# First block's norms from its feature-major x, first two strips in halves, PSUM banks numbered by the begin of a job, six gates inside later products

**Trace summary.** One profiled execution on the slowest core, in us unless ns is written; L12 is line 12 of the kernel. 1 busy time (PEld: TensorE's weight loads), 2 busy tenths in 40 slices (PEclk: granted clock), 3 DMA queues, 4 the chain that ended last, 5 costly groups with the idle time before them and its releaser, 6 DMA issues.

```text
span 616.9 us, 10661 instructions; the slowest of 8 cores (611.4 to 616.9 us)
## 1 busy us (share of the span) xinstructions
PE 588.0 (95%) x3948; PEld 556.4 (90%) x3948; DVE 477.8 (77%) x770; ACT 396.0 (64%) x613; POOL 35.8 (6%) x117
## 2 busy tenths in 40 slices
PE   3699999999999999999999999999999999999993
PEld 3589699898898897889999999999999999999993
DVE  4387899999999999997999988877666666654523
ACT  5568898898998977869555664565454454444410
POOL 4201011011001001100000000000000000000000
PEclk9889999999999999999999999999999999999998
DMA  8947521321232000144486586654765655535502
GB/s 229 289 152 259 167 70 68 88 93 68 69 111 70 0 2 1 69 138 141 134 237 204 143 274 203 192 182 137 215 193 175 179 191 178 177 132 171 181 1 70
DMA packets 28562, 87.18 MB, mean 141 GB/s; under 512 B 3424, under 2 KB 9952, under 8 KB 28384
## 3 DMA queue, kind: packets, MB, share of 16 engines
q1 hardware_dynamic: 27648, 85.23, 44.0%
q10 hardware_dynamic: 864, 1.28, 0.8%
HBM read 85.26 MB, written 1.24 MB: 140 GB/s over the span
## 4 chain that ended last, share of the span: by engine, by line
PE 64%; DVE 17%; ACT 7%; issue 6%; DMA 4%; SPq 1%; DVEq 0%; ACTq 0%
PE ps L345 58%; PE ps L388 6%; DVE ring L701 4%; DMA wraw<-dw 3%; ACT ring L467 2%; DVE ic L758 2%; DVE a L858 1%; DVE ra L819 1%; DVE ra_odd L819 1%; DVE ic L801 1%; DMA wraw<-dt 1%; DVE xl L709 1%; DVE tb L739 1%; SPq L247 1%; DVE ic L771 1%
## 5 line engine op out<-in xcount | busy, mean ns | idle before, releaser
L345 PE MATMUL ps<-xh,ring 128*128 128x414 f32 (+2 forms) x1296 | 302.1, 325 | 13.2 <-DVE xl L709 11.0
L345 PEld LDWEIGHTS ps<-xh,ring 128*128 128x128 f32 x1296 | 220.3, 190 | 19.7 <-issue 15.5
L345 PE MATMUL ps<-xl,ring 128*128 128x414 f32 (+2 forms) x720 | 204.8, 315 | 0.0
L701 DVE TENSOR_TENSOR ring<-wraw,ring 128x1024 fp32r<-128x1024 f32 x124 | 149.8, 1218 | 20.7 <-ACT ring L467 20.6
L345 PE MATMUL ps<-yh,ring 128*128 128x264 f32 x848 | 156.0, 284 | 0.1
L467 ACT ACTIVATE ring<-wraw 128x1024 fp32r<-128x1024 f32 x124 | 128.4, 1049 | 15.3 <-DMA wraw<-dw 15.2
L345 PEld LDWEIGHTS ps<-yh,ring 128*128 128x128 f32 x848 | 131.7, 188 | 0.3 <-issue 0.2
L345 PEld LDWEIGHTS ps<-xl,ring 128*128 128x128 f32 x720 | 127.6, 190 | 3.3 <-issue 3.1
L345 PE MATMUL ps<-yl,ring 128*128 128x264 f32 x424 | 120.1, 283 | 0.0
L758 DVE SCALAR_TENSOR_TENSOR ic<-tb,cst,ic 128x414 f32<-128x414 f32 x120 | 77.6, 647 | 5.7
L345 PEld LDWEIGHTS ps<-yl,ring 128*128 128x128 f32 x424 | 79.9, 188 | 0.0
(11 more groups left out here) (128 smaller groups left out, 534.8 us busy)
## 6 DMA issues: line engine op xcount, KB each, us to landing
wraw<-dw SPq DMA_DIRECT2D x123, 512.0 KB, 4.4
wraw<-dt SPq DMA_DIRECT2D x20, 512.0 KB, 4.7
x<-dx SPq DMA_DIRECT2D x39, 207.0 KB, 4.0
gw<-dgw SPq DMA_DIRECT2D x1, 1024.0 KB, 10.2
dy<-ra SPq DMA_DIRECT2D x4, 132.0 KB, 2.3
dy<-ra ACTq DMA_DIRECT2D x4, 132.0 KB, 2.7
wraw<-dw ACTq DMA_DIRECT2D x1, 512.0 KB, 5.6
x<-dx ACTq DMA_DIRECT2D x1, 207.0 KB, 7.3
```

The source lines that it names most:

```text
L345: mm = nc.tensor.matmul(out, wt[:, c * P:(c + 1) * P], v, start=(first and q == 0), stop=(last and q == 2))
L701: V.tensor_tensor(lo, wraw[:, r % RAW, :], hi.bitcast(f32), SUB).then_inc(raw_used[r % RAW], 1)
```

**Old kernel.**

| | before |
|---|---|
| time, median of 3 runs | 617.68 us (617.42 to 618.09) |
| time of the profiled execution | 619.06 us |
| span of its slowest core (core 4) | 616.9 us |
| spans of the 8 cores | 611.4 to 616.9 us |
| mean granted TensorE clock by core | 0.989 to 0.993 |
| busy: PE, DVE, ACT, POOL | 588.0, 477.8, 396.0, 35.8 us |
| chain that ended last | PE 64%, DVE 17%, ACT 7%, issue 6%, DMA 4% |

**Reference program.**

```python
xn = rmsnorm(x, norm1_g)
x_a, x_b, g_a, g_b = split(xn @ w_in)              # 1024 wide each
c_a = causal_conv4(x_a)
r, i = sigmoid(c_a @ w_r + b_r), sigmoid(c_a @ w_i + b_i)   # 8 heads of 128
a = exp(8 * r * log_sigmoid(lam))
h = scan(a, sqrt(1 - a*a) * i * c_a)               # RG-LRU over the tokens
y_b = (multi_window_mean(x_b) - x_b) @ pool_w * pool_scale
x = x + (sigmoid(g_a) * (h @ w_br_a) + sigmoid(g_b) * (y_b @ w_br_b)) @ w_out
x = x + (silu(g) * u) @ w_down                     # g, u = split(rmsnorm(x, norm2_g) @ w_gu)
y = rmsnorm(x, final_g)
```

**Modification.**

- Block 0 no longer loads its token-major copy. ScalarE squares the eight feature-major tiles of x (`x_square`), VectorE adds them (`x_sum`), and four one-column matmuls (job "c1") sum over the partitions; root and reciprocal follow as before, and "n1" spreads them. "c1" and "n1" run inside ("xa", 2), ahead of its steps 3 and 6.
- The first two strips are loaded and split in halves, and ("xa", 0) and ("xa", 1) advance together over the eight steps (`project_two`). 20 matmuls on a constant tile run ahead of them.
- Block 1's token-major tiles load early, into parts of `ra_odd` and `ic` that are not yet in use.
- A gate pair is "gr" and "gi" of one head. Before, every fourth pair ran inside the projection that opens the next four. Now pairs 0 to 3 stand between ("xa", 4) and ("xa", 6), and six run inside later products than before: 10 in ("xa", 12), 11 in ("xa", 13), 34 in ("xa", 36), 35 in ("xa", 37), 38 and 39 in ("ga", 0).
- Banks go round by the order in which jobs begin (BANK), not end (JOB).
- ("ga", 4) and ("ga", 5) are drained between the last scans.

```diff
 ...
 MIXER = (("ga", 0, KT), *((s, k, k + 1) for k in range(KT) for s in ("gb", "xb")), ("a", 0, AHEAD), ("y", 0, KT), ("a", AHEAD, KT), ("b", 0, KT), ("o", 0, KT))
 
 
-def pe_order():
-    out = [("xa", 0), ("xa", 1), ("n1", 0), ("xa", 2), ("xa", 3)]
-    for p in range(1, QUADS + 1):
-        for n in range(4 * p - 4, 4 * p):
-            out += [("gr", n), ("gi", n)]
+INSIDE = {2: {3: (("c1", 0),), 6: (("n1", 0),)}}
+for p in range(2, QUADS):
+    INSIDE[4 * p] = {KT - 1 if p % 2 else KT - 2: (("gate", 4 * p - 1),)}
+INSIDE[NH - 4] = {KT // 2: (("gate", NH - 6),)}
+INSIDE[NH - 3] = {1: (("gate", NH - 5),)}
+INSIDE[12] = {KT // 2: (("gate", 10),)}
+def pe_order(begun):
+    out = []
+    def gate(n):
+        return [("gr", n), ("gi", n)]
+    def project(n):
+        inner = []
+        for k, pairs in sorted(INSIDE.get(n, {}).items()):
+            for kind, i in pairs:
+                inner += gate(i) if kind == "gate" else [(kind, i)]
+        return [("xa", n)] + inner if begun else inner + [("xa", n)]
+    for n in range(5):
+        out += project(n)
+    out += gate(0) + gate(1) + project(5) + gate(2) + gate(3) + project(6) + project(7)
+    for p in range(2, QUADS + 1):
+        for n in range(4 * p - 4, 4 * p if p < QUADS else 4 * p - 2):
+            if n not in PLACED:
+                out += gate(n)
         if p < QUADS:
             for n in range(4 * p, 4 * p + 4):
-                out.append(("xa", n))
+                out += project(n)
                 if n % KT == 0:
                     out.append(("n1", n // KT))
+    out += gate(NH - 2) + gate(NH - 1)
     for s, first, last in MIXER:
         out += [(s, k) for k in range(first, last)]
     for f in range(FT):
 ...
-RAWS = EARLY[:2] + [("t", 0, q) for q in range(4)] + EARLY[2:] + [("t", b, q) for b in range(1, NB) for q in range(4)] + LATER
+RAWS = EARLY + [("t", b, q) for b in range(2, NB) for q in range(4)] + LATER
 ...
-            return ps[:, JOB[name] % 8, :]
+            return ps[:, BANK[name] % 8, :]
 
         def drain(name):
-            return drained[JOB[name] % 8], JOB[name] // 8 + 1
+            return drained[BANK[name] % 8], BANK[name] // 8 + 1
 
         def strip(name):
 ...
             sp.dma_start(cst[:], dcst).then_inc(consts_in, 16)
-            load_x(0, 0)
-            for k in range(2, KT):
+            sp.dma_start(wraw[:, 0, 0:HALF], dw[0, :, 0:HALF]).then_inc(half_in[0], 16)
+            load_x(0, 1)
+            sp.dma_start(wraw[:, 0, HALF:STRIP], dw[0, :, HALF:STRIP]).then_inc(raw_in[0], 16)
+            for k in range(3, KT):
                 load_x(0, k)
-            for n in range(1, RAW):
-                raw(n)
+            raw(2)
+            raw(3)
+            raw(4)
             sp.dma_start(eye[:], deye).then_inc(eye_in, 16)
+            raw(5)
+            raw(6)
+            sp.dma_start(gw[:], dgw).then_inc(gates_in, 16)
+            raw(7)
+            for q in range(4):
+                sp.dma_start(early_tokens(q), dt[q]).then_inc(tokens_in[q], 16)
             sp.dma_start(init[:], dinit).then_inc(tables_in, 16)
             sp.dma_start(tab[:], dtab).then_inc(tables_in, 16)
-            for n in range(RAW, 7):
-                raw(n)
-            sp.dma_start(gw[:], dgw).then_inc(gates_in, 16)
-            for n in range(7, NE + 4):
-                raw(n)
             for b in range(1, NB):
                 for q in range(4):
 ...
-            def full(name, w, vh, vl, width, before=(), late=None, between=None):
+            def full(name, w, vh, vl, width, before=(), inside=()):
 
                 wh, wl = weights(w)
                 free(name)
                 for k in range(KT):
-                    if between == k:
-                        gates(late)
+                    for kind, n in dict(inside).get(k, ()):
+                        {"gate": gates, "c1": token_sums, "n1": spread}[kind](n)
                     for sm, v in dict(before).get(k, ()):
                         pe.wait_ge(sm, v)
 ...
 
-            def project(n, late=None, between=None):
+            def project(n):
                 full(("xa", n), ("xa", n % KT), lambda k: cols(xh, k), lambda k: cols(xl, k), W,
-                     each(xn_hi, xn_lo, n) if n % KT == 0 else (), late, between)
+                     each(xn_hi, xn_lo, n) if n % KT == 0 else (), INSIDE.get(n, ()))
+            def project_two():
+                for k in range(KT):
+                    pe.wait_ge(xn_hi, k + 1)
+                    pe.wait_ge(xn_lo, k + 1)
+                    for n in range(2):
+                        if k == 0:
+                            pe.wait_ge(half_lo, n + 1)
+                        if k == KT // 2:
+                            pe.wait_ge(raw_used[n], 1)
+                        wh, wl = strip(("xa", n))
+                        mm = product(bank(("xa", n))[:, 0:W], wh, wl, k, cols(xh, k), cols(xl, k), k == 0, k == KT - 1)
+                        if k == KT - 1:
+                            mm.then_inc(ready, 1)
+            def token_sums(b):
+                pe.wait_ge(x_summed, KT - 1)
+                free(("c1", b))
+                for q, c in enumerate(PART):
+                    mm = nc.tensor.matmul(bank(("c1", b))[:, q:q + 1], ra[:, 0, c:c + P], ones[:, 0:1], start=True, stop=True)
+                mm.then_inc(ready, 1)
 
             def column_sum(kind):
 ...
             pe.wait_ge(setup, 1)
-            for p in range(QUADS + 1):
-                if p == 1:
-                    pe.wait_ge(gates_in, 16)
-                if p:
-                    for n in range(4 * p - 4, 4 * p - 1):
+            for _ in range(WARM):
+                nc.tensor.matmul(ps[:, 7, 0:P], ones[:], ones[:], start=True, stop=True)
+            project_two()
+            project(2)
+            project(3)
+            project(4)
+            pe.wait_ge(gates_in, 16)
+            gates(0)
+            gates(1)
+            project(5)
+            gates(2)
+            gates(3)
+            project(6)
+            project(7)
+            for p in range(2, QUADS + 1):
+                for n in range(4 * p - 4, 4 * p if p < QUADS else 4 * p - 2):
+                    if n not in PLACED:
                         gates(n)
                 if p < QUADS:
-                    for n in range(4 * p, 4 * p + 4):
-                        project(n, 4 * p - 1, (None if n > 4 * p or p == 0 else KT - 1 if p % 2 else KT - 2))
-                        if n == 1 or n and n % KT == 0:
-                            spread(n // KT)
+                    project(4 * p)
+                    if p % 2 == 0:
+                        spread(p // 2)
+                    for n in range(4 * p + 1, 4 * p + 4):
+                        project(n)
 
             def own_x(hi):
 ...
-                full(("ga", k), ("ga", k), own_x(xh), own_x(xl), OWN, (), NH - 1, KT // 2 if k == 0 else None)
+                full(("ga", k), ("ga", k), own_x(xh), own_x(xl), OWN, (), {2: (("gate", NH - 2),), 6: (("gate", NH - 1),)} if k == 0 else ())
 ...
-            act.dma_start(wraw[:, 0, :], dw[0]).then_inc(raw_in[0], 16)
-            act.dma_start(x[:, 1, :], dx[0, 1]).then_inc(x_in[1], 16)
+            def half_split_hi(q, part):
+                cut = (slice(0, HALF), slice(HALF, STRIP))[part]
+                act.wait_ge((half_in, raw_in)[part][q], 16)
+                A(ring[:, q, 0, cut], wraw[:, q, cut], ACT.Copy).then_inc((half_hi, w_hi)[part], 1)
+            def x_square(k):
+                act.wait_ge(x_in[k], 16)
+                A(ra[:, k, :], x[:, k, :], ACT.Square).then_inc(x_squared, 1)
+            act.dma_start(x[:, 0, :], dx[0, 0]).then_inc(x_in[0], 16)
+            act.dma_start(wraw[:, 1, 0:HALF], dw[1, :, 0:HALF]).then_inc(half_in[1], 16)
+            act.dma_start(x[:, 2, :], dx[0, 2]).then_inc(x_in[2], 16)
+            act.dma_start(wraw[:, 1, HALF:STRIP], dw[1, :, HALF:STRIP]).then_inc(raw_in[1], 16)
             act.wait_ge(setup, 1)
-            act.wait_ge(consts_in, 16)
+            A(warm[:, 1:2], epsc[:], ACT.Exp)
             act.wait_ge(lam_exp, 1)
             A(lac[:, 3, :], lac[:, 2, :], ACT.Exp, scale=-1.0).then_inc(lam_exp, 1)
-            split_hi(0)
-            for k in range(KT):
-                scaled(0, k)
-            split_hi(1)
-            for q in range(4):
-                token_square(0, q)
-            token_roots(0)
+            A(warm[:, 2:3], epsc[:], ACT.Sqrt)
+            half_split_hi(0, 0)
+            act.wait_ge(consts_in, 16)
+            scaled(0, 0)
+            half_split_hi(1, 0)
+            scaled(0, 1)
+            scaled(0, 2)
+            half_split_hi(0, 1)
+            half_split_hi(1, 1)
+            scaled(0, 3)
+            x_square(0)
+            scaled(0, 4)
+            scaled(0, 5)
+            x_square(1)
+            scaled(0, 6)
+            x_square(2)
+            scaled(0, 7)
+            x_square(3)
             split_hi(2)
+            for k in range(4, KT):
+                x_square(k)
```

(145 more changed lines are left out.)

33 lines of the change are left out of this document (17 added, 16 removed).

**After the run.** New time over old: 0.9901, so faster.

| | before | after |
|---|---|---|
| time, median of 4 runs | 617.88 us (617.42 to 618.31) | 612.11 us (611.68 to 613.22) |
| time of the profiled execution | 619.06 us | 611.95 us |
| span of its slowest core | 616.9 us (core 4) | 610.2 us (core 0) |
| spans of the 8 cores | 611.4 to 616.9, mean 614.4 us | 607.5 to 610.2, mean 608.7 us |
| busy: PE, DVE, ACT | 588.0, 477.8, 396.0 us | 591.6, 482.1, 393.7 us |

The ratio is 0.9901, with a 95% interval of 0.9887 to 0.9915: by the medians 5.8 us faster, where 9.3 us were forecast. In some executions cores of one die run in a slower state, with a granted clock of 0.81 to 0.98 and times of 642 to 682 us here; all times and ratios in this document leave those out.

The account below looks back on a forecast made before the run. TensorE was taken to bound the kernel from 28 us on, so time won at the start passes to the end if VectorE keeps up. 5.8 + 2.4 + 3.0 - 1.5 = 9.7 us, kept as 9.3: 608.4 us, range 605 to 612.5.

Parts of the forecast that it names:

- Three waits of 5.8 us go: At the start, TensorE's waits of 4.25 us for token norms, 0.77 for strip 2, 0.75 between two projections disappear.
- A head start of 3.0 us: First two projections: first product some 1.5 us sooner by half strips, about 1.5 us of slow start hidden side by side.
- the forecast took off only 0.4 us: First two projections side by side: 9.7 us at most cut to 9.3 us, as steps wait for x now and then.
- The third projection begins at about 18 us: Start of block 0: third projection, begun at 27.99 us before, should begin at about 18 us.
- The estimate of 13 us for x and two strips: Loads for block 0: x and two strips landed by about 13 us, from 2.7 MB at 229 to 289 GB/s.
- The clock holds, worth 2.4 us: Third and fourth projections: without the pause the clock should hold, 9.4 us instead of 11.8 us at 0.60.
- 1.5 us of new work and waits inside the third projection: Third projection: column sums, their root and reciprocal, and the spread cost about 1.5 us against the gain.
- The placed gates and the bank numbers count for nothing: Whole kernel: placed gates and bank numbers only keep TensorE fed, given no gain of their own.
- VectorE is the way to the other side: Every block: VectorE takes seven sums, falls behind; gates wait two to three us over five blocks, 620 us; slower 0.04.
- The rival: The way to the other side: VectorE, nearly full, falls behind in every block, ending at 620 us; chance of slower 0.04.

**Why the prediction was right in its direction and too large in its size.**

The forecast was 608.4 us, in a range of 605 to 612.5 us; the kernel took 612.1 us against 617.9 us, 5.8 us less instead of 9.3. Its cause was right: **the gain is the second load of block 0's tokens leaving the path to the first norms.** With block 0's norms taken from that load again, and the rest of the change kept, the kernel took 0.9982 of the time before instead of 0.9901: about 5.0 of 6.1 us (0.0081 of 0.0099) were gone. The waits for the norms and the following strip (3.0 and 2.0 us) and the low clock (0.50 between 25 and 30 us) were back.

- *Three waits of 5.8 us go.* They went: 4.25 us for the norms, 0.77 us for strip 2, 0.75 us between the first two projections. In their place came waits for x inside the pair, 2.1 and 0.4 us on the slowest core.
- *A head start of 3.0 us: the first product 1.5 us sooner, and 1.5 us of slow start hidden by the pair.* This term was mis-sized most. With the 0.75 us between the two projections it promised 3.75 us; on the slowest cores the second projection was done at 20.6 us instead of 21.85 us, 1.25 us sooner. The 2.5 us that are missing are the pair's waits for x, for which the forecast took off only 0.4 us.
- *The third projection begins at about 18 us.* This step failed. It began at 20.8 us on the slowest core, where 27.99 us stood before: 7.2 us sooner and not 10. The forecast's own terms up to there, 5.8 and 3.0 us, give 19.2 us and not 18. The estimate of 13 us for x and two strips was too early for that core, where ScalarE waited for half strips until 11.4 us and for x's sixth tile until 15.5 us. Holding back the strips queued behind them did not help: the norms were then spread at 25.3 us in the mean of the cores, against 25.0 us.
- *The clock holds, worth 2.4 us.* It held: the granted clock between 30 and 35 us went from 0.60 to 1.00 on the slowest core. The 2.4 us were not measured apart from the waits. The 20 early matmuls have no part in it that shows: without them the time was 0.9892 of the time before, the same within the interval, and the clock read 1.00 there too.
- *1.5 us of new work and waits inside the third projection.* Too small. On the slowest core the third to fifth projections took 16.2 us (20.81 to 37.01 us), three at full pace 13.4 us (three matmuls of 0.186 us for each of eight steps): 2.8 us for sums, root, reciprocal and spread.
- *The placed gates and the bank numbers count for nothing.* Here the forecast lost what it did not look for. TensorE spreads a block's norms once per block, which marks its progress: from block 1's spread to block 2's the kernel now takes 49.8 us instead of 48.0 us. At least two things moved there: gate pairs 10 and 11 come later, and with them ScalarE's decays on which VectorE waits; and 1.4 us of VectorE's work on block 0 now follows block 1's x. With the gates alone put back the stretch was 49.2 us, and TensorE waited 0.7 us for a convolution of VectorE instead. With VectorE's order alone put back it stayed at 49.8 us, and the stretch before it grew by 1.8 us. Both together were not put back, so how the 1.8 us divide stays open; the bank numbers were not run alone.
- *VectorE is the way to the other side.* The rival was right in kind and wrong in size. VectorE began its first convolution at 27.8 us, before at 28.0 us, so nearly nothing of TensorE's lead was VectorE's. From there to the x of block 2 it was busy for 76.2 of 81.0 us, before for 76.9 of 86.4 us: the gain came out of its idle time. But it did not fall behind in every block: from block 2's spread to block 4's both kernels take 95.9 us. And with 4.0 us of its work in block 0 left out, the stretch from block 0's spread to block 1's fell by only 0.9 us, while VectorE waited 2.9 us for ScalarE.

The ledger in the mean of the cores: the first spread of norms 0.3 us later, with three quarters of the third projection already done; 6.6 us less from there to block 1's; 1.8 us more to block 2's; nothing to block 4's; 1.2 us less from there to the first down product. What made the last 1.2 us stays open. It is there with the gates back (329.1 us) and with the old norms (328.9 us), against 330.1 us before. But it is not there with VectorE's splits made lighter or its order put back (330.0 us each), and single cores of one kernel differ by 1.2 us in it, so it may be scatter.

That the time fell inside the range is partly luck: the pair's missing 2.5 us, 1.3 us more inside the third projection than allowed and the 1.8 us behind block 1's spread all went one way, and without the unexplained 1.2 us the time would have been some 613.3 us, outside it.

**What to carry to other kernels.**

A load that only serves a small result, such as a norm, is worth replacing by work on data already there, when TensorE waits for that result: here 5.0 us for 2.1 MB. When one engine's start is moved forward, look at when the next engine in the loop starts: here TensorE began its third projection 7.2 us sooner on the slowest core, VectorE its convolutions 0.2 us sooner, and the kernel gained 5.8 us, mostly out of VectorE's idle time (4.8 instead of 9.5 us in the first two blocks). A start moved forward ends when its last operand comes: here the pair began 2 us sooner and ended 1.25 us sooner, as x came no faster. A step moved later to keep one engine fed delays what hangs on it: follow the result (gate, sigmoid, decay, scan, x) through all engines before calling the move free.

**What the runs showed of the hardware.**

- Starting at half pace cost nothing where operands came in slowly: without the early matmuls the pair's matmuls began 0.345 us apart (1.04 us for three), with them 0.19 us apart, and the column sums came at the same time, 22.4 and 22.3 us in the mean of the cores. The profile's granted clock reads 1.00 for 5 to 10 us on all eight cores even so: here the spacing of the matmuls told their pace, and the granted clock did not.
- Cores differ mostly in when their first loads land: the first spread lay between 23.9 and 26.1 us after the change, while the stretch from it to the next was 42.28 to 42.34 us on all eight. The slowest core of that profile was the one on which ScalarE came last to its last tile of x, at 17.5 us, against 15.2 to 17.1 us on the others.
